# First phase of a decoder layer reordered: own tokens first, memory keys among the score rows

## Chip, cores and metric

One Trainium2 chip, 8 cores, one program on each. The time is device microseconds of the slowest core, median of three runs. PE is TensorE, DVE VectorE, ACT ScalarE, POOL GpSimd, SP the engine that issues most transfers.

## The reference

```
h = rms_norm(x)                                  # x: 1024 tokens x 1024
proj = h @ w_in    # pooling | convolution a, g | query | k_c v_c k_s v_s k_w v_w | gates
pool = causal means of 2/4/8/16 tokens           # the last 16 tokens before a token
conv = swish(layer_norm(depthwise(a * sigmoid(g), 31 taps))) @ pw
kc, vc = gelu(blocks_of_32(k_c, v_c) @ w1) @ w2  # 63 compressed blocks
nsa  = gated sum of softmax attentions of 8 query heads over compressed,
       selected (all earlier) and window (512) keys, with position bias
x += rms_norm(concat(pool, conv, nsa) @ w_out)
x += rms_norm(cross_attention(rms_norm(x), memory))   # keys: rms_norm(mem) @ wk
x += rms_norm(relu(rms_norm(x) @ w1) ** 2 @ w2)
```

## The kernel before

Each core computes one block of 128 tokens. Its sequence is turned so that the own block stands last; keys and values are projected for all 1024 tokens, the local parts (a, g, pooling "p", query) only for the own 128 tokens and, but for the query, 32 before them.

Weights come in pieces of 128 x 1024 float32. `PIECES` is the order in which SP asks for them, each into the next buffer that is free (`RAW_KB`, six in the first phase); a piece that follows in a buffer waits until the former was used. Products that must be exact to float32 are made of three passes (`three_pass`): ACT writes a rounded copy (`hi`), DVE the remainder (`lo`), and PE multiplies high by high, high by low and low by high. Pieces in `UNSPLIT` go to PE in plain float32, a matmul of which is two recorded instructions. `piece_ready` waits for the remainder.

The order of each engine's queue is written out by hand. On PE (from line 549): eight memory-key columns `wk`, each 8 chunks of three passes over 256 memory tokens; `kc` and `vc` over 1024 tokens (`t_step`, in banks 0 to 3); six local steps (`local_step`, on `x_sum`, added from the two parts of x on POOL); the broadcast of 1/rms by two matmuls of ones with a diagonal matrix (L608); the query; bias tables; `ks`, query transposes, `kw`, gates; values `vs` and `vw`; the hidden layer of the compression in four pieces each (`compress_hidden`, L646); value transposes. Then the attention: score rows and key tiles in the order `ORDER`. Row (s, r) is head r of subset s, where s is 0, 2 for the selected and 1, 3 for window and compressed keys. A row goes PE scores, DVE maximum (`row_max`, L1482), ACT exponential (`exp_row`, L1079), POOL scaling (L508); a tile goes PE transposes (L709), ACT copy (L1106), DVE remainder (L1510), PE product. Transposed tiles rotate through PSUM banks 4, 5 and 6.

DVE scales keys and values by 1/rms after the product (`block_inputs` for kc and vc, L1396; `projected`, L1338), does the 62 taps of the convolution (`conv_taps`, L1356), and writes remainders. `keys_hi` on ACT (L1035), `keys_lo` on DVE (L1407) and a loop on POOL (L490) split the keys. `inv_rms` (L454, L456) on POOL makes 1/rms from sums of squares. SP writes the bias tables (`bias_tables`, L416 to L427) to memory and reads them back skewed before it asks for "ck". Late weights take buffers 6 to 11 when the score rows are done:

```
eng.wait_ge(at_["qk"], QPK * (len(SUB) - (slot < 9)))
```

## Time and profile before

| what | value |
|---|---|
| median of 3 runs | 383.78 us (383.06 to 385.97) |
| the profiled execution | 382.72 us |
| its longest core's span | 380.9 us (cores 373.6 to 380.9) |
| PE busy on the core shown | 336.9 us, 88% |
| median clock of the dies' cores | 0.979 and 0.976 |

The span is from the first to the last instruction of the slowest core; the profiled execution's own time holds 1.8 us more around it. Rows come from this core's trace. Recorded matmuls overlap in part, so a busy PE is not PE at its peak.

### The profile page before, as it was taken

Reading aid. Unit: us, or ns where it says so; the run is one execution under the profiler, and the core shown is the slowest. Engines: PE = TensorE matmul, PEld = TensorE weight load, DVE = VectorE, ACT = ScalarE, POOL = GpSimd, SP = SyncE. Lnnn points to the kernel's source line nnn. Section 1 sums busy time; section 2 is a strip of 40 time slices with the busy share of each in tenths; the row PEclk is TensorE's granted clock in tenths of the full one; section 3 lists DMA queues with packets and bytes.
Section 4 is the critical chain, followed back from the end, with each engine's and each line's share of the span. In section 5 each row is a group of like instructions: output and inputs, shape, how many; then the busy total and the mean of one; then the engine's idle time right before and its main releaser. Section 6 shows DMA issues by size and latency. Waiting matters only on the chain.

```text
span 380.8 us, 4829 instructions; the slowest of 8 cores (373.6 to 380.9 us)
## 1 busy us (share of the span) xinstructions
PE 336.9 (88%) x1762; PEld 279.8 (73%) x1762; DVE 270.8 (71%) x440; ACT 235.6 (62%) x330; POOL 65.9 (17%) x83
## 2 busy tenths in 40 slices
PE   0799997999989969798979999999799989998993
PEld 0799886848969959576667877888588766777862
DVE  1768602488899944588798868549796777879783
ACT  3777561222640293777796666678788867878861
POOL 1000036000082006276653010000110000000000
PEclk9999999999999998899989999999899999999998
DMA  6999999846931352204457999937889999999951
GB/s 165 325 333 330 308 266 308 294 159 141 137 142 40 111 168 78 88 2 165 145 184 229 286 317 226 332 106 192 296 202 287 324 326 331 301 346 353 300 220 55
DMA packets 25992, 84.91 MB, mean 223 GB/s; under 512 B 4167, under 2 KB 5591, under 8 KB 25968
## 3 DMA queue, kind: packets, MB, share of 16 engines
q1 hardware_dynamic: 24928, 81.45, 69.0%
q0 software_dynamic: 1040, 3.15, 3.6%
q8 instruction: 14, 0.23, 0.2%
q14 instruction: 10, 0.08, 0.1%
HBM read 84.12 MB, written 0.76 MB: 223 GB/s over the span
## 4 chain that ended last, share of the span: by engine, by line
PE 30%; issue 28%; DVE 16%; DMA 13%; ACT 8%; POOL 4%; SPq 0%; DVEq 0%; POOLq 0%; ACTq 0%
DVE ca L1356 5%; PE ps L362 5%; PE ps L363 4%; PE ps L364 4%; DMA raw<-in_in_t 4%; DMA raw<-in_wk 4%; PE ps L596 3%; DMA raw<-in_xn 2%; DMA raw<-in_xT 2%; PE ps L709 2%; PE ps L646 2%; DVE w_l L1267 2%; DVE xl L1259 1%; PE ps L721 1%; PE ps L722 1%
## 5 line engine op out<-in xcount | busy, mean ns | idle before, releaser
L1267 DVE TENSOR_TENSOR w_l<-raw,w_h 128x1024 fp32r<-128x1024 f32 x68 | 82.8, 1245 | 22.8 <-ACT w_h L991 22.4
L991 ACT ACTIVATE w_h<-raw 128x1024 fp32r<-128x1024 f32 x70 | 72.4, 1057 | 13.3 <-DMA raw<-in_w 7.0
L1265 DVE SCALAR_TENSOR_TENSOR w_l<-raw,sm,w_h 128x1024 fp32r<-128x1024 f32 x40 | 49.8, 1283 | 11.2 <-ACT w_h L989 10.9
L989 ACT ACTIVATE w_h<-raw,sm 128x1024 fp32r<-128x1024 f32 x40 | 45.3, 1151 | 13.8 <-DMA raw<-in_w 10.4
L362 PE MATMUL ps<-xh,w_h 128*128 128x512 f32 (+1 forms) x96 | 35.2, 366 | 2.2 <-DVE w_l L1267 2.2
L363 PE MATMUL ps<-xl,w_h 128*128 128x512 f32 (+1 forms) x96 | 34.8, 363 | 0.0
L364 PE MATMUL ps<-xh,w_l 128*128 128x512 f32 (+1 forms) x96 | 34.8, 363 | 0.0
L362 PE MATMUL ps<-w_h,aT_h 128*128 128x512 f32 x76 | 30.5, 401 | 2.5 <-DVE w_l L1265 2.4
L362 PE MATMUL ps<-w_h,hidT_h 128*128 128x512 f32 x64 | 25.7, 402 | 5.3 <-DVE hidT_l L1597 2.9
L362 PE MATMUL ps<-mh,w_h 128*128 128x256 f32 x64 | 19.5, 304 | 11.9 <-DVE w_l L1267 11.9
L363 PE MATMUL ps<-w_l,aT_h 128*128 128x512 f32 x76 | 29.7, 391 | 0.0
L364 PE MATMUL ps<-w_h,aT_l 128*128 128x512 f32 x76 | 29.6, 390 | 0.0
L532 POOL TENSOR_TENSOR rsb<-ssb,half_neg 128x1 f32<-128x1 f32 x3 | 1.7, 564 | 149.5 <-DVE ssb L1555 149.5
L1510 DVE TENSOR_TENSOR pt_l<-ps,pt_h 128x512 fp32r<-128x512 f32 (+1 forms) x28 | 19.0, 686 | 9.0 <-ACT pt_h L1106 8.8
L363 PE MATMUL ps<-w_l,hidT_h 128*128 128x512 f32 x64 | 25.0, 390 | 0.0
L364 PE MATMUL ps<-w_h,hidT_l 128*128 128x512 f32 x64 | 25.0, 390 | 0.0
L362 PEld LDWEIGHTS ps<-mh,w_h 128*128 128x128 f32 x64 | 13.2, 206 | 12.2 <-DVE w_l L1267 12.1
L362 PEld LDWEIGHTS ps<-xh,w_h 128*128 128x128 f32 x96 | 18.0, 188 | 5.5 <-DVE w_l L1267 2.2
L1106 ACT ACTIVATE pt_h<-ps 128x512 fp32r<-128x512 f32 (+1 forms) x28 | 16.3, 600 | 6.8 <-PE ps L709 6.5
L362 PEld LDWEIGHTS ps<-w_h,aT_h 128*128 128x128 f32 x76 | 14.4, 189 | 7.6 <-DVE w_l L1265 4.8
L364 PEld LDWEIGHTS ps<-xh,w_l 128*128 128x128 f32 x96 | 18.0, 188 | 2.6
L363 PEld LDWEIGHTS ps<-xl,w_h 128*128 128x128 f32 x96 | 18.0, 188 | 2.4
(274 smaller groups left out, 790.8 us busy)
## 6 DMA issues: line engine op xcount, KB each, us to landing
raw<-in_w SPq DMA_DIRECT2D x64, 512.0 KB, 11.7
raw<-in_in_t SPq DMA_DIRECT2D x10, 512.0 KB, 10.5
raw<-in_wk SPq DMA_DIRECT2D x8, 512.0 KB, 7.7
raw<-in_xT SPq DMA_DIRECT2D x8, 512.0 KB, 7.4
raw<-in_xn SPq DMA_DIRECT2D x8, 512.0 KB, 8.4
raw<-in_wout SPq DMA_DIRECT2D x8, 512.0 KB, 4.4
raw<-in_wv SPq DMA_DIRECT2D x8, 512.0 KB, 5.0
raw<-in_wq SPq DMA_DIRECT2D x8, 512.0 KB, 6.9
```

What stands on the lines that cost most here:

```text
L362: nc.tensor.matmul(out, lh, rh, start=first, stop=False)
L363: nc.tensor.matmul(out, lh, rl_, start=False, stop=False)
L364: return nc.tensor.matmul(out, ll, rh, start=False, stop=last)
L596: last = nc.tensor.matmul(step_out(j)[0], w[:, k, :], x_sum[:, k, :], start=k == 0, stop=k == KC - 1)
L646: last = nc.tensor.matmul(ps[:, 4 + kv, c0:c0 + 2 * CPAD + 1], w[:, j, :], cm[kv][:, j, half:half + 2 * CPAD + 1], start=half == 0 and j = ...
L989: A(w_h[s][:, :], src, ACT.Copy, scale=smc(gain, k)).then_inc(hi_done, 1)
L991: A(w_h[s][:, :], src, ACT.Copy).then_inc(hi_done, 1)
L1106: A(pt_h[n % NPT][0:rows, :], ps[0:rows, 4 + n % 3, :], ACT.Copy).then_inc(at_["pt_h"], 1)
L1265: V.scalar_tensor_tensor(low, src, smc(gain, k), high.bitcast(F32), ALU.mult, ALU.subtract).then_inc(lo_done, 1)
L1267: V.tensor_tensor(low, src, high.bitcast(F32), ALU.subtract).then_inc(lo_done, 1)
L1356: ins = V.scalar_tensor_tensor(ca[:, c, :], src, w, ca[:, c, :], ALU.mult, ALU.add)
L1510: V.tensor_tensor(pt_l[n % NPT][0:rows, :], ps[0:rows, 4 + n % 3, :], pt_h[n % NPT][0:rows, :].bitcast(F32), ALU.subtract).then_inc(at_["p ...
```

## The change

The local steps come first, in plain float32 on own tokens fetched straight from memory (`own_in`) and scaled by the norm's gain on DVE (`x_scaled`), then query, tables and gates. 1/rms is broadcast in three portions by transposes of a repeated column (`scales_broadcast`). `kc` and `vc` advance together over the chunks of x; `ks`, `kw`, `vs`, `vw` and the compression follow. Convolution taps stand between the remainders of x. `memT` and `wk` are no longer split: ACT multiplies memory by its gain in place, and each memory-key column is 8 float32 matmuls of 256 columns (`memory_key`), one after score row (0,3), each of (1,0) to (1,3) and (2,0) to (2,2); DVE empties them two at a time (`memory_keys`). They are written to bank 6, and transposed tiles rotate through banks 4 and 5. Weights of the memory keys get buffers in the space of x's low part once `vw` is done. The sums of squares are written over their source. GELU of the values, memory's scaling and the compressed keys' copy stand ahead of the first exponential on ACT. SP writes the bias tables ahead of the value weights. The core of the diff:

```diff
-T_STEPS = [("kc", 0), ("vc", 0), ("a", 0), ("g", 0), ("a", 1), ("g", 1), ("p", 0), ("p", 1), ("ks", 0), ("kw", 0),
+T_STEPS = [("a", 0), ("g", 0), ("a", 1), ("g", 1), ("p", 0), ("p", 1), ("kc", 0), ("vc", 0), ("ks", 0), ("kw", 0),
            ("vs", 0), ("vw", 0)]
+T_NO = {step: j + 1 for j, step in enumerate(T_STEPS)}
...
-EARLY = ([("memT", 0), WK[0], ("memT", 1), WK[1], WK[2]] + many("mn", 2) + [WK[3], X[0], WK[4], X[1], WK[5], X[2], WK[6], WK[7]]
-         + T_STEPS[0:1] + X[3:] + T_STEPS[1:2] + XN + T_STEPS[2:8] + many("q", 4))
-MIDDLE = T_STEPS[8:10] + many("v", 2) + CK[:4] + many("cv", 4)
+EARLY = (T_STEPS[0:3] + [XN[7], XN[6]] + T_STEPS[3:6] + many("q", 4) + [("kc", 0), X[0], ("vc", 0)] + X[1:]
+         + [("ks", 0), ("kw", 0)] + XN[:6])
+MIDDLE = many("v", 2) + many("mn", 2) + CK[:4] + many("cv", 4)
+MEMORY = many("memT", 2) + WK
 MLP = [e for n in ("w10", "w11", "w20", "w12", "w21", "w13", "w22", "w23") for e in many(n, 8)]
 LATE = (WOUT[:5] + [("memT2", 0), ("memT2", 1), WOUT[5]] + WV[:2] + WOUT[6:] + WV[2:4] + many("wq", 8) + WV[4:] + many("wo", 8) + MLP)
...
-UNSPLIT = ("ck", "cv", "a", "g", "p", "q")
+UNSPLIT = ("ck", "cv", "a", "g", "p", "q", "memT", "wk")
...
+FILLED = [(0, 3)] + [(1, r) for r in range(QPK)] + [(2, r) for r in range(3)]
...
+                if slot >= 14:
+                    eng.wait_ge(used, USE_NO["v", 1])
+                elif slot >= 12:
+                    eng.wait_ge(used, USE_NO["kw", 0])
...
-                if piece == ("ck", 0):
+                if piece == ("v", 0):
                     bias_tables()
                 wait_raw_free(sp, piece)
-                sp.dma_start(raw_of(piece)[:, :], piece_dram(piece)).then_inc(raw_in[RAW[piece][0]], 16)
+                sp.dma_start(raw_of(piece)[:, :], piece_dram(piece)).then_inc(raw_in[RAW_SEM[piece]], 16)
+                if piece == ("a", 0):
+                    for h in range(2):
+                        sp.dma_start(x_sum[:, 4 * h:4 * h + 4, :],
+                                     a["xT"][4 * h * P:4 * (h + 1) * P, SEQ - LOC:SEQ].rearrange("(k p) c -> p k c", p=P)).then_inc(own_in[h], 16)
             for hf in range(2):
...
-            pool.wait_ge(squared, MT)
-            inv_rms(ss_m[:, :], rs_m[:, :], pow_step[0], 1, rs_done[0])
-            pool.wait_ge(squared, MT + 3)
+            pool.wait_ge(first_in, 16)
             pool.dma_start(onehot[:, :], a["onehot"]).then_inc(rel_in, 16)
-            wait_split(pool, ("x", 7))
-            local = slice(SEQ - LOC, SEQ)
-            pool.tensor_tensor(x_sum[:, :, :], xh[:, :, local].bitcast(F32), xl[:, :, local].bitcast(F32), ALU.add).then_inc(x_summed, 1)
-            pool.wait_ge(squared, MT + NT)
-            pool.wait_ge(x_summed, 1)
-            inv_rms(ss_x[:, :], rs_x[:, :], pow_step[1], 1, rs_done[1])
-
-            for dst, src in ((gw[:, :, :], a["gw"]), (pw[:, :, :], a["pool_w"]),
+            for kv in range(2):
+                for par in range(2):
+                    rows, p0 = slice(HD * par, HD * par + HD), SM[("pos_k", "pos_v")[kv]][0] + 16 * par
+                    if (kv, par) != (0, 0):
+                        pool.wait_ge(cm_pos, 2 * kv + par)
+                    pool.tensor_copy(cm[kv][rows, :, 2 * CPAD:], sm[rows, p0:p0 + 16].rearrange("p (h j) -> p j h", h=2)).then_inc(cm_pos, 1)
+            pool.wait_ge(cm_pos, 4)
+            pool.dma_start(gw[:, :, :], a["gw"]).then_inc(gw_in, 16)
+            pool.wait_ge(squared, 2)
+            inv_rms(ss_x[:, 6:8], rs_x[:, 6:8], pow_step, 1, rs_done)
+            pool.wait_ge(squared, NT)
+            inv_rms(ss_x[:, 0:6], rs_x[:, 0:6], pow_step, 2, rs_done)
+
+            for dst, src in ((pw[:, :, :], a["pool_w"]),
                              (cpw[:, :, :], a["conv_pw"].rearrange("(t p) n -> p t n", p=P)),
                              (cw2v[:, :, :], a["cv2"].rearrange("(t p) n -> p t n", p=P)),
                              (cw2k[:, :, 0, :], a["ck2"].rearrange("(t p) n -> p t n", p=P)),
                              (cw2k[:, :, 1, :], a["ck2"].rearrange("(t p) n -> p t n", p=P))):
...
+            pool.wait_ge(squared, NT + MT)
+            pool.wait_ge(k_lop, 4)
+            inv_rms(ss_m[:, :], rs_m[:, :], pow_step, 3, rs_done)
...
+            for j in range(3):
+                local_step(j)
+            local_step(3)
+            pe.wait_ge(rb_in, 32)
+            scales_broadcast(0, rs_x, (6, 7), lambda n: ps[:, 7, n * P:(n + 1) * P])
+            for j in range(4, 6):
+                local_step(j)
+            query_rows(0)
+            query_rows(1)
+
             pe.wait_ge(rel_in, 16)
             pe.wait_ge(rel_ready, 2)
-            pe.wait_ge(t_ev, 8)
+            pe.wait_ge(bc_ev, 1)
             for b in range(3):
                 ds = slice(b * HALF, min((b + 1) * HALF, NCD + TW))
                 nc.tensor.matmul(ps[:, TABLE_BANK[b], 0:ds.stop - ds.start], rel_rep[:, :, :], onehot[:, ds], start=True, stop=True)\
                     .then_inc(table_mm, 1)
-            t_step(8)
-            pe.wait_ge(rb_in, 32)
-            pe.wait_ge(q_ev, 1)
+            query_rows(2)
+            query_rows(3)
...
+            kc_j, vc_j = T_NO["kc", 0] - 1, T_NO["vc", 0] - 1
+            kc_w, vc_w = step_weights(("kc", 0)), step_weights(("vc", 0))
+            for k in range(KC):
+                if k == 0:
+                    piece_ready(("kc", 0))
+                piece_ready(("x", k))
+                kc_last = step_rows(kc_j, k, kc_w)
+                if k == KC - 1:
+                    kc_last.then_inc(used, 1)
+                if k == 0:
+                    piece_ready(("vc", 0))
+                    pe.wait_ge(table_ev, 2)
+                vc_last = step_rows(vc_j, k, vc_w)
+                if k == KC - 1:
+                    vc_last.then_inc(used, 1)
+                if k == 1:
+                    pe.wait_ge(q_ev, 1)
+                    transposes(ps[:, 4, :], q_nat, 4).then_inc(qt_mm, 1)
...
+                if k == 4:
+                    pe.wait_ge(qt_l, 2)
+                    pe.wait_ge(gate_ev, 1)
+                    scales_broadcast(1, rs_x, range(6), lambda n: ps[:, 4 + n // 4, (n % 4) * P:(n % 4 + 1) * P])
+            last.then_inc(used, 1)
+
+            piece_ready(("kw", 0))
+            pe.wait_ge(bc_ev, 2)
...
+            last.then_inc(v_mm, 1)
+            pe.wait_ge(cv["sq"], 2)
+            channel_mean(ch[:, :, 0:P], ps[:, 0, P:2 * P], cv["var"])
+            pe.wait_ge(t_ev, T_NO["kw", 0])
+            scales_broadcast(2, rs_m, range(MT), lambda n: ps[:, 4, n * P:(n + 1) * P])
+            pe.wait_ge(cv["sd"], 1)
+            for k in range(KC):
+                last = step_rows(vw_j, k, value_weights("vw"))
+            last.then_inc(used, 2)
...
+            def memory_key(m):
+
+                piece = ("wk", m)
+                if m == 0:
+                    pe.wait_ge(mem_scaled, 4 * MT)
+                if m >= 2 and m % 2 == 0:
+                    pe.wait_ge(km_ev, m // 2)
+                pe.wait_ge(raw_in[RAW_SEM[piece]], 16 * RAW_USE[piece])
+                w = chunked(raw_of(piece))
+                for k in range(KC):
+                    rows = raw_of(("memT", k // 4))[:, (k % 4) * MEM:(k % 4 + 1) * MEM]
+                    last = nc.tensor.matmul(ps[:, 6, (m % 2) * MEM:(m % 2 + 1) * MEM], w[:, k, :], rows, start=k == 0, stop=k == KC - 1)
+                last.then_inc(used, 1)
+
+            pe.wait_ge(t_ev, T_NO["vs", 0])
...
-                if n >= 3:
-                    pe.wait_ge(at_["pt_l"], n - 2)
+                if n >= 2:
+                    pe.wait_ge(at_["pt_l"], n - 1)
...
             score_row(0, 0)
             compress_hidden(1, 0)
-            pe.wait_ge(v_lo, 4)
+            pe.wait_ge(v_lo, 2)
             score_row(0, 1)
+            compress_hidden(1, 1)
+            pe.wait_ge(const_in, 80)
             pe.wait_ge(cp["gelu"], 1)
             for ht in range(2):
-                last = nc.tensor.matmul(ps[:, 4, 260:386], cw2k[:, ht, :, :], hid_c[0][:, ht, :], start=ht == 0, stop=ht == 1)
+                last = nc.tensor.matmul(ps[:, 6, 260:386], cw2k[:, ht, :, :], hid_c[0][:, ht, :], start=ht == 0, stop=ht == 1)
             last.then_inc(cp["kc"], 1)
-            score_row(0, 2)
-            compress_hidden(1, 1)
+            compress_hidden(1, 2)
+            compress_hidden(1, 3)
 
             pe.wait_ge(pool_done, 2)
-            pe.wait_ge(gate_ev, 1)
+            pe.wait_ge(v_lo, 4)
             for c in range(2):
-                last = nc.tensor.matmul(ps[:, 6, (2 + c) * P:(3 + c) * P], pw[:, c, :], pm[:, c, :], start=True, stop=True)
-            last.then_inc(cv["pool"], 1)
-            score_row(0, 3)
-            compress_hidden(1, 2)
+                last = nc.tensor.matmul(ps[:, 5, c * P:(c + 1) * P], pw[:, c, :], pm[:, c, :], start=True, stop=True)
             pe.wait_ge(cv["silu"], 2)
             for m in range(2):
                 for c in range(2):
-                    last = nc.tensor.matmul(ps[:, 7, (2 + m) * P:(3 + m) * P], cpw[:, c, m * P:(m + 1) * P], ca[:, c, :],
+                    last = nc.tensor.matmul(ps[:, 5, (2 + m) * P:(3 + m) * P], cpw[:, c, m * P:(m + 1) * P], ca[:, c, :],
                                             start=c == 0, stop=c == 1)
             last.then_inc(cv["pw"], 1)
-            compress_hidden(1, 3)
+            score_row(0, 2)
+            score_row(0, 3)
+            pe.wait_ge(cp["kc_l"], 1)
+            memory_key(0)
...
+                    if (s, k) in FILLED:
+                        memory_key(FILLED.index((s, k)))
...
+            his(("xn", 7), ("xn", 6))
+            act.wait_ge(bc_mm, 1)
+            A(rx_bc[:, SEQ - 2 * P:], ps[:, 7, 0:2 * P], ACT.Copy).then_inc(bc_ev, 1)
...
+            his(("x", 4), ("xn", 5))
+            act.wait_ge(bc_mm, 2)
+            A(rx_bc[:, 0:4 * P], ps[:, 4, :], ACT.Copy)
+            A(rx_bc[:, 4 * P:6 * P], ps[:, 5, 0:2 * P], ACT.Copy).then_inc(bc_ev, 1)
+            his(("v", 0), ("v", 1))
...
             keys_hi(0)
-            hi(("v", 1))
+            his(("mn", 0), ("mn", 1))
             keys_hi(1)
...
             gelu(0)
+            hi(("memT", 0))
+            hi(("memT", 1))
+            act.wait_ge(cp["kc"], 1)
+            A(kw_h[:, :, WIN:WIN + NCMP], by_group(ps[:, 6, 260:386]), ACT.Copy).then_inc(k_hi, 1)
+            gelu(1)
...
+            def memory_keys(j):
+
+                dve.wait_ge(used, USE_NO["wk", 2 * j + 1])
+                V.tensor_tensor(km[:, 2 * j:2 * j + 2, :], ps[:, 6, :].rearrange("p (m t) -> p m t", m=2),
+                                rm_bc[:, :].unsqueeze(1).broadcast_to([P, 2, MEM]), ALU.mult).then_inc(km_ev, 1)
...
+            los(("kc", 0), ("x", 1))
+            conv_taps(0, 6)
+            lo(("x", 2))
+            conv_taps(6, 12)
+            lo(("x", 3))
...
+            lo(("x", 7))
+            conv_taps(34, 40)
+            lo(("ks", 0))
+            lo(("kw", 0))
+            conv_taps(40, 2 * TAPS)
+            block_inputs(0)
+            block_inputs(1)
+            projected(("ks", 0), tmp[0][:, :])
+            los(("v", 0), ("v", 1))
             keys_lo(0)
...
+                    if keys_done < KC // 2 and (s, k) > FILLED[2 * keys_done + 1]:
+                        memory_keys(keys_done)
+                        keys_done += 1
```

## Rows read from the trace of the kernel before

**Rows 1.** The page, section 1: busy time and share of the span.

```profile
PE 336.9 (88%) x1762; PEld 279.8 (73%) x1762; DVE 270.8 (71%) x440; ACT 235.6 (62%) x330; POOL 65.9 (17%) x83
```

**Rows 2.** Stages: length, busy us of PE, PEld, DVE, ACT, POOL, clock, DMA, GB/s.

```profile
0.00:10.80 10.80, 0.00 (x0) 0.00 (x0) 2.96 (x6) 4.73 (x9) 1.90 (x10) 1.00 0.83 219
10.80:38.60 27.80, 26.56 (x194) 26.10 (x195) 20.83 (x34) 18.92 (x23) 0.92 (x2) 1.00 1.00 302
38.60:60.60 22.00, 21.96 (x98) 17.85 (x96) 7.00 (x12) 12.74 (x20) 6.23 (x6) 1.00 1.00 309
60.60:83.40 22.80, 22.50 (x119) 17.05 (x119) 13.53 (x24) 3.93 (x5) 4.08 (x9) 1.00 0.78 249
...
109.50:111.70 2.20, 0.02 (x1) 0.00 (x0) 2.20 (x2) 2.13 (x4) 1.07 (x1) 1.00 0.00 0
111.70:126.00 14.30, 14.29 (x73) 12.86 (x74) 14.13 (x36) 0.88 (x2) 3.28 (x2) 0.88 0.13 38
...
135.30:153.00 17.70, 14.88 (x100) 13.41 (x98) 8.67 (x24) 11.49 (x22) 6.48 (x8) 0.90 0.41 127
153.00:175.20 22.20, 18.26 (x102) 14.70 (x101) 16.31 (x49) 16.70 (x38) 11.05 (x17) 0.92 0.11 39
...
200.00:380.00 180.00, 165.18 (x753) 131.56 (x752) 136.97 (x139) 129.49 (x150) 9.75 (x12) 0.99 0.85 267
```

**Rows 3.** Groups of instructions, 0 to 135 us: busy, mean ns, idle before them.

```profile
L596 PE MATMUL ps<-x_sum,raw 128*128 128x160 f32 x96 | 13.4, 300 | 0.3 <-DMA raw<-in_in_t 0.3
...
L1259 DVE SCALAR_TENSOR_TENSOR xl<-raw,sm,xh 128x1024 fp32r<-128x1024 f32 x8 | 10.2, 1281 | 0.9 <-ACT xh L980 0.7
...
L618 PE MATMUL ps<-raw,x_sum 128*128 128x512 f32 x16 | 7.0, 592 | 0.0
L490 POOL TENSOR_TENSOR ks_l<-tmp,ks_h 64x1024 fp32r<-64x1024 f32 x2 | 6.6, 3304 | 39.1 <-ACT ks_h L1035 39.0
L1407 DVE TENSOR_TENSOR ks_l<-tmp,ks_h 64x1024 fp32r<-64x1024 f32 x2 | 4.5, 2266 | 1.7 <-ACT ks_h L1035 1.7
L1035 ACT ACTIVATE ks_h<-tmp 64x1024 fp32r<-64x1024 f32 x4 | 4.2, 1057 | 2.0 <-DVE tmp L1338 1.9
...
L1306 DVE TENSOR_TENSOR km<-ps,rm_bc 128x256 f32<-128x256 f32 x8 | 3.2, 417 | 0.0
```

**Rows 4.** Stretches, memory-key matmuls alone: length, PE busy (count), clock, DMA.

```profile
10.00:16.40 6.40, 5.50 (x17) 1.00 1.00 298
16.40:25.40 9.00, 8.94 (x48) 1.00 1.02 332
```

**Rows 5.** Stretches, the convolution taps (L1356) alone on DVE.

```profile
92.00:98.20 6.20, 5.87 (x22) 1.00 1.07 135
111.00:118.00 7.00, 6.40 (x14) 0.76 0.24 75
```

**Rows 6.** SP's timeline: start, length, what it issues.

```profile
86.80 0.33 SPq L416 DMA_DIRECT2D near<-table  x1
...
98.77 0.43 SPq L427 DMA_DIRECT2D cmp_mask<-in_cmp_mask  x1
```

**Rows 7.** DMA issues: KB each, median us from issue to landing.

```profile
raw<-in_in_v SPq DMA_DIRECT2D x2, 512.0 KB, 5.0
```

**Rows 8.** Timeline, one key tile: PE's transposes, ACT's copy, DVE's remainder.

```profile
161.86 0.60 PE L709 MATMUL ps<-ident,p_sel 128*128 128x128 f32 x4
...
162.49 0.60 ACT L1106 ACTIVATE pt_h<-ps 128x512 fp32r<-128x512 f32 x1
...
163.24 0.68 DVE L1510 TENSOR_TENSOR pt_l<-ps,pt_h 128x512 fp32r<-128x512 f32 x1
```

**Rows 9.** Timelines of PE, ACT, POOL: first score row, first exponential, last scaled row.

```profile
135.29 0.48 PE L692 MATMUL ps<-ks_h,q_st 128*128 128x512 f32 x1
...
141.47 1.11 ACT L1079 ACTIVATE p_sel<-ps,nmx 128x1024 f32<-128x1024 f32 x1
...
152.32 1.19 POOL L508 TENSOR_SCALAR p_sel<-p_sel,rsum,gates 128x1024 f32<-128x1024 f32 x1
```

More of the change, by code:

```diff
@@ L653, in channel_mean, with compress_hidden @@
                 last.then_inc(done, 1)
-            t_step(10)
-            t_step(11)
+            pe.wait_ge(consts_set, 3)
+            pe.wait_ge(cv["ca"], 1)
+            pe.wait_ge(t_ev, T_NO["vc", 0])
+            channel_mean(ca, ps[:, 0, 0:P], cv["mean"])
+            vs_j, vw_j = T_NO["vs", 0] - 1, T_NO["vw", 0] - 1
+            for k in range(KC):
+                if k % 4 == 0:
+                    piece_ready(("v", k // 4))
+                last = step_rows(vs_j, k, value_weights("vs"))
+            last.then_inc(v_mm, 1)
[4 more added lines that the diff above has]
+            pe.wait_ge(cv["sd"], 1)
+            for k in range(KC):
+                last = step_rows(vw_j, k, value_weights("vw"))
+            last.then_inc(used, 2)
+            def compress_hidden(kv, i):
+                piece = (("ck", "cv")[kv], i)
+                pe.wait_ge(raw_in[RAW_SEM[piece]], 16 * RAW_USE[piece])
+                w, half, c0 = chunked(raw_of(piece)), i % 2, (2 * CPAD + 2) * (i // 2)
+                for j in range(8):
+                    last = nc.tensor.matmul(ps[:, 6 + kv, c0:c0 + 2 * CPAD + 1], w[:, j, :], cm[kv][:, j, half:half + 2 * CPAD + 1],
+                                            start=half == 0 and j == 0, stop=half == 1 and j == 7)
+                last.then_inc(used, 1)
             def values_transposed(b):
@@ L1037, in _ @@
             keys_hi(0)
-            hi(("v", 1))
+            his(("mn", 0), ("mn", 1))
             keys_hi(1)
-            act.wait_ge(gate_mm, 1)
-            A(gates[:, :], ps[:, 6, 0:24], ACT.Sigmoid, scale=rs_x[:, OWN:OWN + 1]).then_inc(gate_ev, 1)
+            for c in range(2):
+                act.wait_ge(cv["dev"], c + 1)
+                A(ch[:, c, 0:P], ca[:, c, :], ACT.Square).then_inc(cv["sq"], 1)
+            act.wait_ge(cv["var"], 1)
+            A(sd[:, :], ps[:, 0, P:2 * P], ACT.Sqrt, bias=smc("eps")).then_inc(cv["sd"], 1)
+            act.wait_ge(bc_mm, 3)
+            A(rm_bc[:, :], ps[:, 4, 0:2 * P], ACT.Copy).then_inc(bc_ev, 1)
+            for c in range(2):
+                act.wait_ge(cv["z"], c + 1)
+                A(ca[:, c, :], ca[:, c, :], ACT.Silu, bias=smc("ln_b", c), scale=smc("ln_g", c)).then_inc(cv["silu"], 1)
             def by_group(x):
```

409 lines of the change are left out of this document (165 added, 244 removed).

## The prediction

> **What bounds the kernel now.** I read section 1 of the page, then busy time by stage, then each engine's timeline. The page names TensorE (PE) as the busiest engine by far, 88% of the span [rows 1]; the stages say where the other 12% is [rows 2]. PE does nothing for 10.8 us, until the first memory-key weights are loaded and split. From 38.6 to 109.5 it hardly stops, though one reads DMA at 1.00 and 309 GB/s beside it: before 60 us both are full. Then come two holes: 109.5 to 111.7 (a value weight still being split on VectorE, DVE) and the attention, 135.3 to 175.2, where PE is busy for 14.88 of 17.7 and 18.26 of 22.2 us, so 6.8 us idle. From 200 on PE is busy for 165 of 180 us, and weights are fetched into buffers that PE's own progress frees. So an edit before 175 moves the end by what it moves on PE: its instructions and its holes. I keep a ledger of these two, up to score row (2,3), the last one before which a memory key is computed (175.2).
>
> **Clock.** A stretch of rows at 0.90 for 17.7 us and 0.92 for 22.2 us means, with levels 2.4 and 1.2 GHz, 3.5 + 3.6 us at the low level, half of which, 3.5 us, is lost; 0.88 over 111.7 to 126 means 3.4 us low, 1.7 lost [rows 2]. Each followed a PE idle of about 1.5 to 2.8 us. At the start the granted clock reads 1.00, yet PE is slow: two of the three passes read mh, so 48 instructions are 24 chunks, in 8.94 us 0.37 each, while the first 17 take 5.50 us, 0.65 a chunk [rows 4]: 2.3 us lost.
>
> **Part 1, memory keys leave the first phase.** The stretch to 38.6 disappears. PE now starts on own tokens: "a" weights and two slices of x, a fetch and one multiplication on DVE. Three fetches instead of four or more must land and nothing is split, so I take 8.8 us (bounds 8 and 12: the slices are short rows, of a kind which no row shows). The slow start of 2.3 us falls on them instead. 8.8 + 2.3 against 38.6: **-27.5 us**. Local projections, query, tables and gates keep their instructions (48 matmuls 13.4 us, 8 query matmuls 7.0 us [rows 3]). Two diagonal matmuls of 512 columns (0.88 each) give way to ten transposes of about 0.11 (four take 0.45 before their drain [rows 8]) in all: -0.5. The old holes go: 0.3 (60.6 to 83.4), 2.2 and the 1.7 of clock [rows 2]: -4.2.
>
> **Part 2, new waits of the first phase.** Five, in PE's order.
> (1) Keys and compression values now advance together, chunk by chunk of x. PE needs 22.0/8 = 2.75 us a chunk [rows 2]; DVE has one split (1.28, [rows 3]) and six convolution taps (5.87/22 = 0.267 each, [rows 5]), 2.88 us, and between them the query's split. PE alone would be ready near 57 (11.1, then 20.9 for what stands in 60.6 to 83.4 without the diagonals, some 1.8 for gates, 22.5 for both products and a transpose). DVE has chunk 1 split at 38.0 (its copy follows the query's on ACT), then six chunks of 2.88 and 1.0 for the query beyond the taps it displaces, 56.3; the last chunk takes PE to 59.1: +2.1. The bounds are 0 and 9: taps took 6.40/14 = 0.457 while POOL split keys [rows 5], and POOL is quiet here, so I take the former. GPSIMD Engine Reference (Key points) in the Trainium skill says that POOL and VectorE contend when the VectorE instruction has two SBUF inputs; these taps do, the two prices agree with it, and by it too the quiet price holds here.
> (2) SP now writes the bias tables ahead of the value weights rather than ahead of "ck". Its last "xn" waits for the split of "kw", which on DVE follows the last x (56.3), six taps and the split of "ks": near 60.5. The tables hold SP from 86.80 to 99.2 now, 12.4 us [rows 6]. So values are asked for at 73.5; 5.0 us to land [rows 7], a copy on ScalarE (ACT) and a split of 2.4 together: 81. PE is through with window keys at 78.9 (59.3, then 11.0 for keys by half of the 22.0, 0.7 for transposes, 7.2 for 640 columns, 0.6 for the mean): +2.1. The bounds are 0 and 5.
> (3) ACT takes both value copies before the keys' four (4.2 us [rows 3]): to 85; DVE's two key splits 4.5: 89.6; window keys projected 90.5; their copies (640 of 1024 columns, 3): 93.5; only then the squares of the convolution, 94.0. PE finished "vs" at 92.1: +1.9.
> (4) POOL scales the memory's rms only after its own four key splits: 6.6 us for the first two [rows 3], then the window's two (3.3 by size) from 93.5: 96.9, and 1.0 for the power: 98. The broadcast stands on PE's queue ahead of "vw", and with it all values, compression and scores: 98 against 94.6, **+3.4**.
> (5) After two such holes the clock falls once: +1.7, as after 111.7. Bounds: 0 and 3.4. In a separate sentence, as it changes nothing in the sum: the Trainium skill (TensorE: Matmul & The Clock Gate, HAM oscillation) warns that waits between bursts send the array back to half rate; the holes at 109.5 and in the attention agree.
> Sum +11.2. Score row (0,0) moves from 135.3 by -27.5 -0.5 -4.2 +11.2 = **-21.0**, to 114.3.
>
> **Part 3, memory keys in the attention.** Three rounded passes become one float32 matmul of 256 columns. An instruction pair of 160 columns costs 13.4/48 = 0.28 us, of 512 columns 7.0/8 = 0.88 [rows 3], so 256 cost 0.44 and 64 of them **+28.0 us** of PE. Copies and splits of eight weights go, but ACT and DVE had room for them beside the transfers. The old idle and low clock of the attention go, as filled: -6.8 -3.5 = -10.3. What the eight pieces do not fill:
> - ACT has GELU of the compressed values ahead of the first exponential. PE's compression products and rows take 9.7 us from row (0,0); GELU 0.8, a table load 1.3, an exponential 1.11: row (0,2) can start at +13.1, PE is ready at +11.2: 1.9. Today the first exponential is 6.2 us after row (0,0) [rows 9], tomorrow about 12.
> - The fourth row's exponential ends near +19.4, POOL's scaling at +21.5 (today 153.51 - 135.29 = 18.2 [rows 9]). PE has one memory key for it and idles 2.8.
> - These two lower the clock once: 1.8.
> - Keys 2, 4 and 6 wait for DVE to empty the bank. DVE comes to it after the split of the tile transposed just before: transposes' end, 0.60 on ACT, 0.68 on DVE [rows 8], then 512 columns (two of 0.417 [rows 3], less one start, 0.75): 2.2 us with gaps, against one score row of 0.65 on PE: 1.6 + 1.6, and 0.9 for key 6 with a product and a longer row: 4.1.
> Sum 10.6. From row (0,0) to (2,3) the time changes by +28.0 -10.3 +10.6 = **+28.3**.
> Two transposed tiles instead of three in PSUM: bank reuse is transposes 0.45, copy 0.60, split 0.68, some 1.9 for two tiles, against 0.9 of PE each. It bites at the end of the attention, where copies on ACT already set the pace: 0, up to 1.
> What lies behind (2,3) shifts whole: buffers of the late weights are freed by rows (2,3) and (3,3), and the stage has PE at 92% with DMA at 0.85 [rows 2], neither able to catch up alone.
>
> **Total** -21.0 + 28.3 = +7.3 on the profiled execution of 382.72: 390.0. The median of the three runs is 1.1 above that execution, which lies within their spread; between 390.0 and 391.1 I take **390.5**.
>
> **Rivals.**
> A, fuller filling (chance 0.25): the waits of Part 2 vanish except DVE's pace and POOL's (5.5), no second low clock, and keys 2, 4, 6 wait half. 7.3 - 5.7 - 1.8 - 2.0 = -2.2, or 381 to 386 with the terms between. For it: values may be fetched earlier than the table rows say. Against: each wait follows from an order in a queue.
> B, clearly faster (0.11), on the other side, by one mechanism: SP. If it comes to the value weights 7 us before PE wants them (xn buffers freed near 53 rather than 60.5), values, key copies, POOL's splits and the memory scale all move up behind them, and the phase keeps only DVE's pace: +2.1 instead of 11.2, giving -1.8; with memory-key waits of 2 instead of 4.1 and no low clock in the attention, 377. It decides once "v" lands before 70. Against: "xn" is behind eight splits at 2.9 us each.
> C, the extra passes are not as costly as thought, so the change does not move work but saves it: three passes took 64 x 0.37 = 23.8 us at full pace [rows 4], so float32 at 28.0 costs 4.2 more. Were it 0.37 as well, the time would be 386.3. The two float32 prices speak against it (0.02).
> D, worse (in the forecast's side, 0.12): taps at 0.457 in Part 2 for half of them, a start at 11: 396 to 398.
>
> **How the numbers follow.** A measurement of this kernel can tell about 1% from no change, 3.8 us. Forecast 0.50 and D 0.12 are over 387.6: slower 0.62. A and C fall within 1%: 0.27. B: 0.11. Range: A's lower terms end at 381, D at 398; B is left out below with a little of D above: 381 to 398.
>
> **What would show it.** Right: PE's first matmul at 8 to 10 us; row (0,0) near 114; a hole of 3 us before "vw" released by POOL's or ACT's broadcast chain; 64 float32 matmuls at 0.43 between rows; holes of 1.6 us before keys 2 and 4 released by DVE; row (2,3) near 182; the rest as long as before. Wrong: value weights landing before 70, first row before 108, or memory keys that start with no wait.

## The result, and the profile after

The changed kernel takes 408.8 us (408.22 to 409.5) against 384.9 for the kernel before on the same chip: ratio 1.063 (1.057 to 1.068). The forecast was 390.5, its range 381 to 398: the sign was right, the size was not.

The profiled execution took 409.09 us, its slowest core 407.3 (core 3). Since the slowest core is another one each time, I compare mean times of all eight cores at three marks: the first score row; the last matmul of row (2,3), behind which no memory key is left; and the end. In some executions, most of all on the chips used later, the cores of one die run at a lower granted clock and end some per cent later, so that these marks tell more than the end time alone.

| mean of 8 cores, us | first row | from there to row (2,3) | from there to the end | span |
|---|---|---|---|---|
| before | 133.2 | 39.2 | 205.7 | 378.1 |
| after | 128.2 | 66.8 | 208.0 | 403.0 |
| difference | -5.0 | +27.6 | +2.3 | +24.9 |
| forecast | -21.0 | +28.3 | 0 | +7.3 |

So the attention did what was forecast, and the first phase gave 5 us where 21 were forecast. The stages of core 3 (columns as in [rows 2]) show where:

```profile
0.00:9.70 9.70, 0.00 (x0) 0.00 (x0) 0.89 (x2) 1.49 (x2) 3.70 (x15) 1.00 0.79 183
9.70:37.10 27.40, 26.40 (x133) 21.74 (x133) 7.67 (x23) 7.85 (x13) 0.92 (x2) 1.00 0.96 290
37.10:62.60 25.50, 24.83 (x100) 18.89 (x100) 23.66 (x53) 15.63 (x20) 0.00 (x0) 0.93 0.81 240
62.60:69.90 7.30, 7.28 (x32) 5.55 (x30) 7.04 (x25) 4.03 (x8) 0.00 (x0) 1.00 0.60 192
69.90:71.80 1.90, 0.00 (x0) 0.00 (x0) 0.00 (x0) 0.08 (x1) 1.65 (x3) 1.00 0.47 104
71.80:85.90 14.10, 14.02 (x76) 12.74 (x76) 9.48 (x9) 0.87 (x2) 3.34 (x5) 0.88 1.09 153
85.90:92.40 6.50, 0.03 (x1) 0.03 (x1) 1.31 (x2) 2.43 (x3) 0.00 (x0) 0.78 1.09 356
92.40:106.20 13.80, 13.67 (x52) 10.76 (x52) 8.25 (x9) 10.37 (x15) 7.91 (x3) 0.86 0.57 189
106.20:110.60 4.40, 0.00 (x0) 0.00 (x1) 4.22 (x8) 0.83 (x2) 3.96 (x4) 0.93 0.00 0
110.60:127.60 17.00, 16.97 (x126) 16.99 (x127) 10.41 (x29) 4.40 (x8) 0.00 (x0) 0.92 0.21 63
...
220.00:400.00 180.00, 166.02 (x760) 132.52 (x759) 135.40 (x135) 128.90 (x149) 10.12 (x12) 0.99 0.88 267
```

The reader looks for lines where PE's first number is 0: at 69.9, at 85.9 and at 106.2, 12.8 us in all, against one such line of 2.2 us in [rows 2]; and at the clock, under 1.00 from 37.1 to 62.6 and in every stretch from 71.8 on. The late stage (last line) is as busy as in [rows 2]. PE's waits up to 135 us name what ended each hole (waited for, us in total, times, longest):

```profile
PE ps L568 <- DVE x_sum L1339: 10.7, 2, 9.7
PE ps L367 <- DVE w_l L1326: 6.5, 1, 6.5
PE ps L583 <- POOL rs_m L470: 4.5, 1, 4.5
PE ps L583 <- POOL rs_x L470: 2.0, 1, 2.0
PE ps L367 <- DVE xl L1318: 0.7, 2, 0.5
```

The longest is for the value weights. SP's timeline gives their history; compare [rows 6]:

```profile
64.19 0.43 SPq L427 DMA_DIRECT2D near<-table  x1
64.66 0.50 SPq L428 DMA_DIRECT2D cmp<-table  x1
69.50 0.32 SPq L432 DMA_DIRECT2D tn<-near  x1
...
78.47 0.67 SPq L438 DMA_DIRECT2D cmp_mask<-in_cmp_mask  x1
79.18 1.00 SPq L445 DMA_DIRECT2D raw<-in_in_v  x2
```

The DMA issues of that stretch (KB each, median us to landing; compare [rows 7]), and ACT's longest wait in it:

```profile
raw<-in_in_v SPq DMA_DIRECT2D x2, 512.0 KB, 11.0
```

```profile
ACT w_h L1047 <- DMA raw<-in_in_v: 16.2, 1, 16.2
```

SP holds the bias tables from 64.2 to 79.1, asks for the values, and they take 11.0 us to land. PE was through with the window keys at 85.85 and starts the value products at 92.37.

POOL's timeline shows the other large hole. Its four key splits stand ahead of the memory's rms:

```profile
96.42 6.70 POOL L498 TENSOR_TENSOR ks_l<-tmp,ks_h 64x1024 fp32r<-64x1024 f32 x2 [21.28 <-ACT ks_h L1094]
104.91 4.24 POOL L498 TENSOR_TENSOR kw_l<-tmp,kw_h 64x640 fp32r<-64x640 f32 x2 [1.79 <-ACT kw_h L1094]
...
109.68 0.80 POOL L470 TENSOR_TENSOR rs_m<-ss_m,half_neg 128x2 f32<-128x2 f32 x1
```

In the attention, the memory keys and PE's waits are (first line: busy, mean ns, idle before; the others: 125 to 200 us):

```profile
L718 PE MATMUL ps<-raw,raw 128*128 128x256 f32 x128 | 29.8, 387 | 3.4 <-DVE km L1358 3.4
```

```profile
PE ps L718 <- DVE km L1358: 3.4, 3, 1.4
PE ps L744 <- ACT p_sel L1143: 2.6, 1, 2.6
PE ps L761 <- POOL p_sel L519: 2.0, 1, 2.0
PE ps L761 <- DVE pt_l L1564: 1.3, 2, 0.9
```

### The profile page after: what moved, and what is told of

Its sections match the earlier page's. It is cut to its first block, busy times and chain, and to the rows that moved or that the text cites. A ratio compares the mean times of both kernels' runs of the same rounds, so it can differ in the third digit from the quotient of the medians.

```text
span 407.3 us, 4678 instructions; the slowest of 8 cores (395.5 to 407.3 us)
## 1 busy us (share of the span) xinstructions
PE 349.9 (86%) x1702; PEld 286.0 (70%) x1702; DVE 256.7 (63%) x412; ACT 223.6 (55%) x322; POOL 63.9 (16%) x83
## 4 chain that ended last, share of the span: by engine, by line
PE 36%; issue 29%; DVE 11%; DMA 10%; ACT 8%; POOL 3%; SPq 3%; DVEq 0%; POOLq 0%; ACTq 0%
PE ps L718 6%; PE ps L367 5%; PE ps L368 5%; PE ps L369 5%; PE ps L568 4%; DMA raw<-in_in_v 3%; DMA x_sum<-in_xT 2%; PE ps L761 2%; DVE ca L1397 2%; DVE xl L1318 2%; DMA raw<-in_memT 2%; DMA raw<-in_xT 2%; PE ps L696 1%; DMA cmp<-table 1%; PE ps L773 1%
## 5 line engine op out<-in xcount | busy, mean ns | idle before, releaser
L1326 DVE TENSOR_TENSOR w_l<-raw,w_h 128x1024 fp32r<-128x1024 f32 x60 | 71.2, 1224 | 30.6 <-ACT w_h L1047 30.4
L1047 ACT ACTIVATE w_h<-raw 128x1024 fp32r<-128x1024 f32 x62 | 63.5, 1053 | 29.9 <-DMA raw<-in_in_v 16.2
L367 PE MATMUL ps<-xh,w_h 128*128 128x512 f32 (+1 forms) x96 | 38.8, 404 | 7.2 <-DVE w_l L1326 6.5
L368 PE MATMUL ps<-xl,w_h 128*128 128x512 f32 (+1 forms) x96 | 37.1, 387 | 0.0
L1166 ACT ACTIVATE pt_h<-ps 128x512 fp32r<-128x512 f32 (+1 forms) x28 | 16.4, 597 | 37.5 <-PE ps L761 37.3
L369 PE MATMUL ps<-xh,w_l 128*128 128x512 f32 (+1 forms) x96 | 37.0, 385 | 0.0
L718 PE MATMUL ps<-raw,raw 128*128 128x256 f32 x128 | 29.8, 387 | 3.4 <-DVE km L1358 3.4
L718 PEld LDWEIGHTS ps<-raw,raw 128*128 128x128 f32 x128 | 24.6, 194 | 7.7 <-DVE km L1358 4.4
L367 PEld LDWEIGHTS ps<-xh,w_h 128*128 128x128 f32 x96 | 19.7, 205 | 12.3 <-DVE w_l L1326 7.4
L568 PE MATMUL ps<-x_sum,raw 128*128 128x160 f32 x96 | 17.1, 347 | 10.7 <-DVE x_sum L1339 10.7
L1010 ACT ACTIVATE raw<-raw 128x1024 f32<-128x1024 f32 x10 | 10.6, 1061 | 25.9 <-DMA raw<-in_xn 25.6
L568 PEld LDWEIGHTS ps<-x_sum,raw 128*128 128x128 f32 x96 | 16.4, 229 | 11.0 <-issue 9.7
## 6 DMA issues: line engine op xcount, KB each, us to landing
raw<-in_w SPq DMA_DIRECT2D x64, 512.0 KB, 12.3
```

The costliest lines, as they stand in the source:

```text
L367: nc.tensor.matmul(out, lh, rh, start=first, stop=False)
L368: nc.tensor.matmul(out, lh, rl_, start=False, stop=False)
L369: return nc.tensor.matmul(out, ll, rh, start=False, stop=last)
L568: last = nc.tensor.matmul(step_out(j)[0], w[:, k, :], x_sum[:, k, :], start=k == 0, stop=k == KC - 1)
L718: last = nc.tensor.matmul(ps[:, 6, (m % 2) * MEM:(m % 2 + 1) * MEM], w[:, k, :], rows, start=k == 0, stop=k == KC - 1)
L1010: A(scratch, src, ACT.Square, accum_out=out).then_inc(done, 1)
```

## The experiments

Five chips were used. Marks are means of the eight cores of one traced execution; lists of waits are of its slowest core unless a core is named. The kernel before was traced on three chips: its first row came at 133.2, 132.1 and 131.8; that of the changed kernel on two: 128.2 and 127.9. Two of the runs below change nothing ahead of the first row, and have it at 127.4 and 128.9. So differences of this mark under 1.5 us are not told from chance.

**The changed kernel with one order undone each** (a second chip, where the kernel before took 389.8; ratios here are by the medians of all runs, and the changed kernel itself was not run on this chip).

Bias tables behind the value weights:

```
-                if piece == ("v", 0):
+                if piece == ("ck", 0):
                     bias_tables()
```

> The changed kernel with the bias tables written and read back ahead of the compression weights again, as before the change; nothing else moves. Theory: the skewed reads of the tables stand in the transfer queue ahead of the value weights, which land 11 us after they are asked for; PE idles 6.5 us for them and then runs 3 us at 1.2 GHz. Value weights would be asked for about 12 us earlier, PE's hole ahead of the first value product would shrink from 6.5 us to under 1, and the time would fall by 6 to 9 us, to 400 to 403. Rival: the hole belongs to the order of splits on ACT and DVE (value copies ahead of the keys' copies) or moves to the masks, which the score rows need; then it falls by less than 3 us.

405.6 us (403.3 at the least), 1.041 of the kernel before; 400 to 403 was expected. First row at 120.9, 7.3 earlier than in the changed kernel; the rest as long (67.0). PE's waits up to 135 us:

```profile
PE ps L568 <- DVE x_sum L1339: 10.9, 2, 9.1
PE ps L583 <- POOL rs_m L470: 4.5, 1, 4.5
PE ps L583 <- POOL rs_x L470: 2.6, 1, 2.6
PE ps L667 <- ACT ch L1101: 0.9, 1, 0.9
```

The wait for value weights is gone (0.3 us in the mean of the cores, 6.3 in the changed kernel), the one for rs_m is untouched. Values were now asked for at 64.8, and still took 9.3 us to land, with no table read beside them: a long landing needs no tables, and what the edit took away is in the main the late asking.

The memory's rms broadcast behind the window values on PE's queue:

```
-            scales_broadcast(2, rs_m, range(MT), ...)
             pe.wait_ge(cv["sd"], 1)
...
+            scales_broadcast(2, rs_m, range(MT), ...)
             pe.wait_ge(t_ev, T_NO["vs", 0])
             values_transposed(0)
```

> The changed kernel with PE's transposes that broadcast the memory's 1/rms moved from ahead of the window values' product to behind it. Theory: they block PE's queue for 4.5 us until POOL has split all keys and made the power, and nothing between needs them; the hole goes, with 1 to 2 us of low clock: 403 to 405. Rival: what stands behind (values projected on DVE, convolution) ends just as late, so the hole only moves and the time falls by under 1.5 us.

407.9 us (407.5 to 408.6), 1.047; 403 to 405 was expected. First row 125.2, 3.0 earlier. The hole of 4.5 is gone:

```profile
PE ps L568 <- DVE x_sum L1339: 11.6, 2, 9.8
PE ps L367 <- DVE w_l L1326: 8.5, 1, 8.5
```

The wait of 8.5 stands on PE's queue ahead of the place that the edit touches, so the edit did not lengthen it. This wait differs between cores and executions: 4.4 to 8.7 us among the cores of the changed kernel's first trace, 6.3 in their mean, 7.4 in its second trace, 8.0 here.

Each memory key's bank emptied by DVE ahead of the row's maximum, not behind it:

```
                 if what == "row":
-                    if keys_done < KC // 2 and (s, k) > FILLED[2 * keys_done + 1]:
+                    row_max(s, k)
+                    if keys_done < KC // 2 and (s, k) == FILLED[2 * keys_done + 1]:
                         memory_keys(keys_done)
                         keys_done += 1
-                    row_max(s, k)
```

> The changed kernel with DVE emptying two memory-key columns right behind the row maximum that follows the second of them, ahead of the tile's remainder instead of behind it. Theory: the waits of PE ahead of memory keys 2, 4 and 6 (1.4, 1.4 and 0.6 us, 3.4 in all) go and nothing replaces them: 405 to 406. Rival: the tile's remainder, now behind the emptying, becomes the later one and PE waits for it at the next transposes: no change within 1 us.

408.7 us (404.6 to 409.5), 1.049; 405 to 406 was expected. From the first row to (2,3) 63.5 us, 3.3 less, and no wait for km is left among PE's waits. It is what the three waits had lasted, 3.4 (3.3 in the mean of the cores).

Memory keys with one of eight chunks; seven eighths of their products are left out:

```
-                for k in range(KC):
+                for k in range(1):
```

> The changed kernel with one chunk of eight in each memory-key column (64 float32 matmuls become 8), so the memory keys are not computed in full; loads and emptying stay. Theory: each column is pure PE time on the path, 3.44 us for eight chunks, 0.43 per chunk, so 56 chunks less give at most 24 us; rows and tiles have holes of 7 to 10 us that come back, so the time falls by 14 to 19 us, to 390 to 395. Rival: the attention is bound by the exponentials and their scaling, keys only fill holes, and the time falls by under 8 us.

391.3 us (390.1 to 392.3), ratio to the kernel before about 1.004. From the first row to (2,3) 47.2 us, 19.6 less, where 7/8 of 29.8 us of matmuls, 26.1, were left out. So 6.5 us of what the keys fill comes back without them, partly as idle time and partly as a lower clock: 0.87 over these 48.4 us (core 2), where the changed kernel has 0.95 from 127.6 to 195.0 (core 3).

```profile
127.60:176.00 48.40, 38.12 (x222) 32.05 (x221) 23.98 (x70) 25.60 (x59) 16.59 (x22) 0.87 0.48 158
```

But with one eighth of the keys, 3.7 us, the stage is still 8.0 longer than before: 4.3 us come from the new order, in which the first exponential is late, from waits and from the clock (by subtraction, not shown one by one).

**The three together, beside the changed kernel** (third chip, kernel before 390.1).

> The changed kernel itself, on the same chip as the three runs below, so that their differences are taken on one chip. Both theories: 1.06 of the kernel before, near 409 us.

412.5 us (412.0 to 412.7), ratio 1.057 (1.054 to 1.060); first row 127.9.

> Changed kernel with three edits together: bias tables after the value weights, the memory's rms broadcast moved on PE's queue behind the window values, and each memory key's bank emptied by VectorE ahead of the row's maximum. If the loss is made of separate waits on PE's path, the gains of the single edits add: 4.5 to 6 (tables) + 4.5 (broadcast hole) + 3 (keys), some 11 to 13 us, so 396 to 398 where the changed kernel has 409. If instead something behind each wait (DMA supply, the split engines) sets the pace and the holes only move, the three together give no more than the best alone, about 5 us: 404.

395.0 us (394.3 to 397.5), ratio 1.013 (1.007 to 1.019): 17.5 us under the changed kernel on the same chip. 11 to 13 had been expected from adding up the single gains, 5 if the holes only moved. First row 115.6 and from there to (2,3) 63.6: 12.3 and 4.1 less than the changed kernel on this chip. So the waits are separate ones and their gains add. That 12.3 is more than 7.3 + 3.0 is not told from chance, as two differences of this mark stand in the sum. With the tables undone alone the rms still held PE for 4.5; here neither wait is left.

```profile
PE ps L568 <- DVE x_sum L1339: 9.3, 1, 9.3
PE ps L568 <- DMA raw<-in_in_t: 2.6, 2, 2.1
PE ps L744 <- ACT p_sel L1143: 1.8, 1, 1.8
PE ps L367 <- ACT sd L1103: 1.0, 1, 1.0
PE ps L583 <- POOL rs_x L470: 0.9, 1, 0.9
```

**What the rest of the first phase hangs on** (fourth chip, kernel before 386.3).

> The kernel before itself, so that the spans and clocks of its eight cores stand beside those of the three runs below, on the same chip. Ratio 1.00.

385.4 us, ratio 0.999 (0.996 to 1.002).

The fourth edit concerns the rms of the tokens. The expectation below describes it wrongly: the edit puts four token slices ahead of the key weights, where all six had stood behind, so that the key weights come later and the last two slices come when they did.

```
-         + [("ks", 0), ("kw", 0)] + XN[:6])
+         + XN[:4] + [("ks", 0), ("kw", 0)] + XN[4:6])
```

> The three edits and a fourth: the last two slices of the token rows for the squares are asked for behind the key-selection and window weights, so that these weights are fetched and split first. With the squares later, POOL's power for the tokens' rms should be late too, unless the copy of the window weights was what held it. Theory that the hole of 2 to 2.6 us before it is an order on ScalarE and moves the end: with the hole gone 1.005 to 1.01 of the kernel before, 2 to 4 us under the one with three edits. Rival, that the squares then come later by the two fetches: hole of 3 us or more, 1.015 to 1.02.

395.2 us, ratio 1.024 (1.019 to 1.030); first row 117.0, not earlier than the 115.6 of the three edits. The wait for rs_x is still there (2.0 us in the mean of the cores, for 1.1 with three edits), and one for the key weights has come up (1.9 for 0.3):

```profile
PE ps L583 <- POOL rs_x L470: 2.7, 1, 2.7
PE ps L367 <- DVE w_l L1326: 1.6, 1, 1.6
```

There is no gain, and neither theory was tested, since both were about another order. What the run shows is that fetching the key weights later brings a wait for them and doesn't take away the one for rs_x.

> The four edits, and the two slices of the core's own tokens are asked for ahead of the first weights. If the start is held by the slices alone, the first matmul goes from 9.5 to 8.5 us and the end moves by 1 us; if by all that must arrive in the first 20 us (DMA full), the local projections end at the same time as with four edits, within 0.5 us, and so does the kernel.

```
+                if piece == ("a", 0):
+                    (the two loads of x_sum)
                 wait_raw_free(sp, piece)
                 sp.dma_start(raw_of(piece)...)
-                if piece == ("a", 0):
-                    (the two loads of x_sum)
```

399.1 us median with a wide spread (393.4 to 412.9), ratio 1.020 (1.012 to 1.028); first row 117.2 against 117.0. PE starts later, at 10.0 us in the mean of the cores against 8.9 with four edits, now released by the weights; the local projections end at 27.9 against 27.8. The start is held by all that must arrive, not by the slices.

**One part of the change alone, in the kernel before** (first on the chips above, without a traced control for two of them; then once more, beside a control, on a fifth chip).

> Kernel before with one part of the change only: the bias tables written by the sync engine ahead of the value weights instead of ahead of the compression weights. Theory that this order is what made the value weights late in the changed kernel (asked for some 12.4 us later and landing in 11 us instead of 5, among the skewed reads): a hole of 5 to 12 us before the value products, and the end later by much of it: +4 to +10 us. Rival, that the values are asked for early enough in the kernel before to hide it: within 1%.

> Kernel before with one part of the change only: the memory-key weights are used unsplit, as one float32 matmul of 256 columns for each chunk instead of three rounded passes, still ahead of everything in the first phase. Theory that the arithmetic costs what the two prices say (28.0 us against 23.8 at full pace, less 2.3 of slow start and part of the 10.8 of start, as no split is waited for): -2 to +3 us of the kernel before. Rival, that float32 in itself is what makes the changed kernel slow (weight loads not hidden, clock): +8 us or more.

> Kernel before with the second value weight copied and split ahead of the key splits, so that the 2.2 us hole at 109.5 goes, and with it perhaps the lower clock after it (1.7 us). Theory that a hole on PE's path in the first phase moves the end by its length and takes the clock down behind it: -2 to -4 us, and a granted clock over 0.95 from 112 to 126. Rival, the hole returns further on (keys not split in time): 0, with a hole of 1 us or more between 112 and 135.

First rows at 143.7, 142.7 and 138.3; medians 406.5, 397.2 and 393.6 against 386.3, 390.1 and 390.1. The last two ran at a clock of about 0.81 to 0.90 in stretches where PE had no gap, so I had them again:

> The kernel before itself, traced on the same chip as the three runs below: first score row at 132 to 134 us, ratio 1.00.

> The kernel before with the bias tables ahead of the value weights, a second time and beside a traced control. If that order alone makes the values late: holes of 4 to 5 and 3 to 4 us before the value products released by VectorE's splits, first score row 8 to 12 us after the control's, end +8 to +12. If the first run was disturbed only: first row within 2 us of the control's.

> The kernel before with float32 memory keys in the first phase, a second time and beside a traced control. If a lower granted clock on the earlier chip made the 9.5 us, the memory keys end within 1 us of the control's 38.6 and the first row within 2. If float32 costs more than its 128 x 0.214 us: memory keys end 4 us or more after the control's and so does the first row, at a granted clock of 1.00.

> The kernel before with the second value weight split ahead of the keys, a second time and beside a traced control. If holes of the first phase add up: first row 2 to 4 us ahead of the control's. If the hole only moves to where the keys are split: a wait of 2 us or more for VectorE's window value copy, first row within 1 us of the control's or later.

| same chip, mean of 8 cores | first row, us | against the control |
|---|---|---|
| before_ctl | 131.8 | |
| tables ahead of the values | 143.8 | +12.0 |
| float32 memory keys, still first | 138.0 | +6.2 |
| second value weight split ahead of the keys | 133.8 | +2.0 |

The shortest of all runs on this chip end in the same order: 383.7 for the kernel before, 394.8, 390.6 and 385.9 for the three.

Tables ahead of the values (the edit is the first one above, reversed) move the first row by 12.0 us, but not all of it is the order's. Cores 0 to 3 ran this trace's last stretch before the row at a clock of 0.81, without a hole (shown in the last section), and have the row 14.5 later than the control's. Cores 4 to 7 had no such stretch: there it comes at 142.0 against 132.6, **+9.5**, waits and the low clock behind each of them. On core 4 PE waits 9.5 us for split weights in 60 to 140 us, 9.2 of them for the two value weights, where the control waits 1.9:

```profile
PE ps L362 <- DVE w_l L1267: 9.5, 3, 6.0
```

```profile
PE ps L362 <- DVE w_l L1267: 1.9, 2, 1.6
```

Float32 memory keys (weights unsplit, one matmul for three):

```
-UNSPLIT = ("ck", "cv", "a", "g", "p", "q")
+UNSPLIT = ("ck", "cv", "a", "g", "p", "q", "wk")
...
-                    last = three_pass(ps[:, m, 0:MEM], hi[:, k, :], lo[:, k, :], mh[:, k, :], ml[:, k, :], ...)
+                    last = nc.tensor.matmul(ps[:, m, 0:MEM], w[:, k, :], mh[:, k, :], ...)
```

Memory (`mh`) is kept in float32 too; its remainder is still written, though no product reads it. In the mean of the cores these matmuls start at 9.5 (control 10.9) and end at 40.8 (control 37.3); then PE waits 2.3 us for the weights of the local projections, where the control waits 0.1. That the buffers, full for longer, held these weights back is argued, not tested. 3.5 and 2.2 are most of the 6.2. So the +8 or more of the rival in the first expectation is not reached, and the -2 to +3 of its theory is exceeded. Core 4's row:

```profile
L555 PE MATMUL ps<-mh,raw x128: 379/379/792, 9.5 to 39.3; 128*128 128x256 f32 x128
```

The second value weight ahead of the keys:

```
-            keys_hi(0)
             hi(("v", 1))
+            keys_hi(0)
...
-            keys_lo(0)
...
-            conv_taps(24, 38)
+            conv_taps(24, 30)
+            keys_lo(0)
+            conv_taps(30, 38)
```

Ratio 1.005 (0.998 to 1.012). On core 4 the control's hole of 1.6 before the value product went, and two of 0.7 and 2.4 came 14 and 19 us later, for copies which DVE had now behind other work (the wait for hid_ck is in the control too, with 1.2):

```profile
PE ps L662 <- DVE vw_t L1336: 2.4, 1, 2.4
PE ps L736 <- ACT hid_ck L1052: 1.4, 1, 1.4
PE ps L662 <- DVE vs_t L1338: 0.7, 1, 0.7
```

A hole that is removed is a gain only if nothing else is late by then.

## Why the prediction was wrong, point by point

**Right.** PE's first matmul fell into its bounds (9.7 us for 8.8). The waits came where they were put: PE for the value weights, PE for POOL's rms behind its key splits, memory keys 2, 4 and 6 for DVE. In the attention +27.6 us came out for the +28.3 forecast: matmuls 29.8 for 28.0, the late first exponential 2.6 for 1.9, POOL's scaling 2.0 for 2.8, DVE's bank waits 3.4 for 4.1. The late stage hardly changed (+2.3 from row (2,3) to the end for 0, not explained further). Rivals A and B fell, for the waits were there. C fell too: as the prediction's prices had it, float32 costs more than three passes. D had the sign but neither its size (396 to 398), its taps (10.6/38 = 0.279 us while the keys advance, near the 0.267 taken) nor a start at 11.

**Wrong: Part 2, above all item (2).** For core 3, from the forecast's marks to the trace's:

- Gates done at 37.1 for the 33.8 of the prediction's terms (11.1 + 20.9 + 1.8): +3.3. PE began 0.9 later, waited 1.0 for the second slice of own tokens, and the float32 matmuls of the start ran slow for longer (17.1 us busy where [rows 3] has 13.4, 1.4 beyond the 2.3 allowed).
- Item (1), key and value compression: 25.5 for 25.3 (to the forecast's 59.1), right in length but not by its mechanism. PE waited 0.7 us for splits of x (1.0 in the mean of the cores) where 2.1 were put down for DVE's pace; what filled the time was the clock, 0.93, or 1.8 us. That is luck. (The terms 11.1, 20.9, 1.8 and 22.5 add up to 56.3, where the prediction went on with 57.)
- PE done with window keys at 85.9 for 78.9: another +3.5. The hole of 1.9 for rs_x has no term in the prediction: it never asked who waits for the last of the token squares. The clock of 0.88 over 14.1 us behind it lost 1.7.
- **Item (2), the value weights.** Forecast: asked for at 73.5, landed at 78.5, split at 81, a hole of 2.1 with bounds of 0 and 5. Trace: asked at 79.2, landed near 90, split at 92.4, a hole of 6.5. Of the 11.4 us by which the split is late (the pieces are rounded and make 11.7), 3.1 come from SP reaching the tables at 64.2 instead of 61.1, 2.6 from the tables taking 15.0 instead of 12.4 (the stores alone hold SP 4.3 us before the first read, for 1.6 before), and 6.0 from a median landing of 11.0 instead of 5.0. The 5.0 of [rows 7] was taken for a price of the transfer, but it is one of a queue with room: here fetches stood ahead and beside it. The tests bear the order out: undone it gives 7.3 of the first phase back; made alone in the kernel before, it costs 9.5 on the cores without the 0.81. How the 6.0 of landing divide between what stood ahead and what ran beside, no run separates.
- Items (3) and (4) were right in size: from the end of the token values to the start of the window values 5.5 us in the trace (105.4 to 110.9), 5.9 in the forecast.
- Item (5), one fall of the clock, 1.7 with a bound of 3.4. Over the stretches in which PE worked, one less the clock, times the length, gives 1.8 + 1.7 + 1.9 + 1.4 = 6.8 us on this core. The rule weighed in the prediction, TensorE: Matmul & The Clock Gate (HAM oscillation) in the Trainium skill, that waits between bursts send the array back to half rate, agrees with the three stretches behind the holes of 1.9, 6.5 and 4.4 us (0.88, 0.86 and 0.92). The first fall, within 37.1 to 62.6, followed a gap of only 0.5 us behind the sixteen small matmuls of the gates (24 columns each). The prediction counted one fall and had four.

On core 3 these make +3.3 +0.2 +3.5 +4.4 (hole) +1.9 (clock in the value product) = 13.3, and the trace has row (0,0) at 127.65 for 114.3; what else differs cancels. In the mean of the cores the miss is 16.0, because the 135.3 of [rows 9] belonged to a core that stood 2.1 above the mean and core 3 stands 0.5 below.

Why the bounds failed with it: each was drawn around its own term, while the terms share causes. A late split delays SP, SP delays the fetch, the fetch falls into a busier stretch, PE idles longer, the clock falls. This chain is read from one trace, not tested link by link. The stages of the first phase that missed by more than 1 us in length all came out longer.

With three orders undone the first row is at 115.6 and the kernel at 1.013: of the 5.7% that the change costs on that chip, 4.4 are the price of three places in queues, not of what is computed where. What the remaining 1.3% is made of was not separated. No version tried here beats the kernel before.

## What to carry to other kernels

When a block of transfers is put ahead of another on one queue, the time at which the later one is asked for moves by the block's whole stay in the queue, and its landing must be priced in the traffic of its new place, not by the landing it has now. Bounds of a chain of waits don't average out: widen the late end of all of them together. And a hole is worth what is left once the next late thing is known: two holes in series may each give their length (7.3 and 3.0 alone, 12.3 together), or one may give nothing, as others come up behind it (the value weight in the kernel before).
